# Input weights of a hybrid layer read by columns from the input in every segment, without a scratch copy

### What is the reference?

```python
h = rms_norm(x, norm1_w)
proj = jnp.einsum('bsd,dc->bsc', h, w_in)
sb_qkv, gdn_qkv, gdn_gate, gdn_a, gdn_b = jnp.split(proj, ...)
# 8 heads of stick-breaking attention on sb_qkv, 4 heads of a gated delta net on the rest
x = x + jnp.einsum('bsc,cd->bsd', mix, w_out)
x = x + peer_ffn(rms_norm(x, norm2_w), ...)   # per token: 8 heads x top 16 of 16384 experts,
                                              # u row (4 KB) dotted with the token, v row (4 KB) added
```

### What does the change do?

Before, segment 0 loads each pair's weights by columns from `w_in` (for each of 128 partitions 8 pieces of 256 floats, 1 KB) and stores the tile to the scratch tensor `d_w`, 8 KB in a run for each partition; segments 1 to 3 load it from there. Afterwards every segment loads by columns from `w_in`, and the scratch tensor, its 14 stores and their semaphores are gone. Waits on those stores go with them; GpSimd's wait before its first gather is now for the end of the first projection.

```diff
-    d_w = scratch("d_w", (NP, P, KC * 256))
...
+            def w_cols(j):
+                col = PAIR_COLS[PAIRS[j][0]] + 256 * PAIRS[j][1]
+                return w_in[0].rearrange("(k p) n -> p k n", p=P)[:, :, col:col + 256]
+
             def w_load(g, j):
...
-                if g == 0 and j >= ahead:
-                    sp.wait_ge(w_saved[slot], 16 * times)
-                if g == 0:
-                    col = PAIR_COLS[PAIRS[j][0]] + 256 * PAIRS[j][1]
-                    src = w_in[0].rearrange("(k p) n -> p k n", p=P)[:, :, col:col + 256]
-                else:
-                    src = d_w[j].rearrange("p (k c) -> p k c", k=KC)
-                sp.dma_start(w_slot(g, j), src).then_inc(w_landed[slot], 16)
-
-            def w_save(j):
-                slot, times = slot_of(0, j)
-                sp.wait_ge(w_landed[slot], 16 * (times + 1))
-                sp.dma_start(d_w[j].rearrange("p (k c) -> p k c", k=KC), w_slot(0, j)).then_inc(w_saved[slot], 16)
+                sp.dma_start(w_slot(g, j), w_cols(j)).then_inc(w_landed[slot], 16)
...
                     if n < NCH and n % 2 == 0:
-                        if g == 0:
-                            w_save(n // 2)
                         if n // 2 + ahead < NP:
...
-            for n in range(PW_FIRST):
-                sp.wait_ge(w_saved[n], 16 * len(range(n, NP, PW_FIRST)))
             sp.wait_ge(projected, NCH)
             sp.dma_start(w_q_sb, peer_w_q[0].rearrange("(k p) n -> p k n", p=P)).then_inc(wq_landed, 16)
...
             pool.wait_ge(fold_copied, 2)
-            for n in range(1, PW_FIRST - 1):
-                pool.wait_ge(w_saved[n], 16 * len(range(n, NP, PW_FIRST)))
+            pool.wait_ge(projected, NCH)
```

More of the change, by code:

```diff
@@ L428, in hybrid_layer_kernel @@
         w_landed = [sem(f"w_landed{n}") for n in range(PW_FIRST)]
-        w_saved = [sem(f"w_saved{n}") for n in range(PW_FIRST)]
         ab_landed = sem("ab_landed")
```

### What did one profiled run look like?

How to read it: one execution, slowest core, us unless ns; L and a number is a source line. 1 busy time by engine, 2 the same in 40 slices (tenths; PEclk the granted TensorE clock), 3 DMA queues, 4 the chain that set the end, 5 groups by cost and what they waited for, 6 DMA issues and landing times.

```text
span 3425.1 us, 44715 instructions
## 1 busy us (share of the span) xinstructions
PE 2346.4 (69%) x15137; PEld 1294.7 (38%) x15137; DVE 2308.4 (67%) x5581; ACT 904.6 (26%) x2550; POOL 2277.9 (67%) x2091
## 2 busy tenths in 40 slices
PE   7777646976847867768668867668757764344476
PEld 6556523654424345444244345444224420000011
DVE  3538888776788787766887787767786676444400
ACT  3323212332213222323124222324113311111122
POOL 1002775656767777776777777776777777777675
PEclk9889767988969878878778879878868885555566
DMA  7643998999999999999999999999999999999999
GB/s 231 228 155 117 308 344 311 394 380 367 355 335 399 409 390 413 409 407 407 396 373 398 410 395 413 407 408 407 405 361 397 408 394 365 403 409 409 409 402 369
DMA packets 389012, 1258.31 MB, mean 367 GB/s; under 512 B 43629, under 2 KB 92850, under 8 KB 380594
## 3 DMA queue, kind: packets, MB, share of 16 engines
q0 software_dynamic: 294912, 1073.87, 80.7%
q1 hardware_dynamic: 75442, 139.62, 11.1%
q10 hardware_dynamic: 18432, 41.95, 3.4%
HBM read 1217.50 MB, written 37.78 MB: 366 GB/s over the span
## 4 chain that ended last, share of the span: by engine, by line
POOL 23%; DVE 22%; DMA 21%; PE 19%; issue 9%; ACT 3%; DVEq 2%; ACTq 1%; SPq 0%; POOLq 0%
POOL u_ring L732 12%; DMA v_ring<-in_peer_v,idxT 12%; PE zz L1614 12%; POOL v_ring L749 10%; DVE u_ring L1168 7%; DMA u_ring<-in_peer_u,idx 6%; PE va L1614 3%; DMA u_ring<-in_peer_v,idxT 2%; PE rr L1614 1%; PE ox L1614 1%; DMA work<-d_w 1%; DVE work L1501 1%; DVE work L1444 1%; DVE work L1438 1%; DVE work L1434 1%
## 5 line engine op out<-in xcount | busy, mean ns | idle before, releaser
L732 POOL DMA_INDIRECT u_ring<-in_peer_u,idx x1024 | 1159.9, 1133 | 726.0 <-DVE work L1508 284.5
L749 POOL DMA_INDIRECT v_ring<-in_peer_v,idxT x960 | 1049.0, 1093 | 377.5 <-issue 241.2
L1168 DVE SCALAR_TENSOR_TENSOR u_ring<-u_ring,hn_t 128x1024 f32<-128x1024 f32 x896 | 1066.1, 1222 | 191.1 <-DMA u_ring<-in_peer_u,idx 185.1
L1614 PE MATMUL va<-v_ring,column 128*32 128x256 f32 x7680 | 756.7, 495 | 616.2 <-DMA v_ring<-in_peer_v,idxT 556.1
L1614 PE MATMUL zz<-work 128*128 128x256 f32 (+3 forms) x2880 | 651.7, 387 | 56.3 <-DVE work L1345 18.7
L1614 PEld LDWEIGHTS va<-v_ring,column 128*32 128x32 f32 x7680 | 193.9, 123 | 1145.0 <-DMA v_ring<-in_peer_v,idxT 906.4
L1614 PEld LDWEIGHTS zz<-work 128*128 128x128 f32 (+1 forms) x2880 | 480.1, 207 | 249.3 <-issue 136.7
L813 ACT ACTIVATE column<-onehot,wT 128x32 f32<-128x32 f32 x1024 | 285.2, 315 | 773.2 <-PE va L1614 734.1
L1168 DVE SCALAR_TENSOR_TENSOR u_ring<-u_ring,zz 128x1024 f32<-128x1024 f32 x128 | 156.2, 1221 | 170.4 <-DMA u_ring<-in_peer_u,idx 170.4
L1570 DVE TENSOR_TENSOR y_buf<-va,y_buf 128x1024 f32<-128x1024 f32 x8 | 9.8, 1221 | 172.1 <-PE va L1614 172.1
L1614 PE MATMUL rr<-work,later 128*128 128x512 f32 x144 | 94.7, 764 | 44.3 <-DVE work L1364 31.0
(11 more groups left out here) (314 smaller groups left out, 2737.0 us busy)
## 6 DMA issues: line engine op xcount, KB each, us to landing
work<-d_w SPq DMA_DIRECT2D x42, 1024.0 KB, 8.7
work<-in_w_out ACTq DMA_DIRECT2D x64, 512.0 KB, 10.0
u_ring<-in_peer_u,idx POOLq DMA_INDIRECT x1024
v_ring<-in_peer_v,idxT POOLq DMA_INDIRECT x960
work<-d_kT SPq DMA_DIRECT2D x36, 256.0 KB, 8.4
work<-d_v SPq DMA_DIRECT2D x36, 256.0 KB, 7.1
w_q_t<-in_peer_w_q SPq DMA_DIRECT2D x1, 8192.0 KB, 24.4
w_q_t<-in_w_in SPq DMA_DIRECT2D x7, 1024.0 KB, 6.0
```

The costliest lines, as they stand in the source:

```text
L732: g.indirect_dma_start(u_ring[:, n % RU, :], None, u_rows, bass.IndirectOffsetOnAxis(idx[b % 2][:, s:s + 1], 0)).then_inc(u_landed[n % RU] ...
L749: g.indirect_dma_start(v_row(n), None, v_rows, bass.IndirectOffsetOnAxis(idxT[b % 3][:, t:t + 1], 0)).then_inc(v_landed[slot] if slot < RV ...
L1168: v.scalar_tensor_tensor(u_ring[:, m % RU, :], u_ring[:, m % RU, :], 1.0, token, ALU.mult, ALU.mult, accum_out=dots[:, s:s + 1]).then_inc( ...
L1614: return t_.matmul(out_, lhsT, rhs, start=start, stop=stop, skip_group_check=True)
```

### What were the times without the change?

| | before |
|---|---|
| time, median of 3 runs | 3422.55 us (3419.77 to 3422.59) |
| span of the profiled execution | 3425.1 us |
| PE / VectorE / ScalarE / GpSimd busy | 69% / 67% / 26% / 67% |
| DMA | 1258.31 MB in 389012 packets, mean 367 GB/s |
| DMA queue of the gathers (software) | 1073.87 MB, 80.7% of 16 engines' span |
| DMA queue of SyncE's loads and stores | 139.62 MB, 11.1% |
| chain that ended last | POOL 23%, DVE 22%, DMA 21%, PE 19%, issue 9% |
| of it, DMA of the weights from scratch | 1% |

### What was expected?

The prediction took DMA engines kept full by expert-row gathers from about 330 us on as the bound. It summed 3422.5 - 5 (stores) + 39 (engine time) + 6 (waits) to about 3462 us, range 3428 to 3500.

### Did it help?

The edit cost 1.6% of the run time.

The changed kernel took 3482.22 us (median of 4 runs, 3475.28 to 3490.35) against 3422.57 us before: a ratio of 1.0157, 95% interval 1.0136 to 1.0177. The forecast was 3462 us, 3428 to 3500.

What follows compares the result with a forecast made beforehand.

Steps and rivals of the forecast that it cites:

- The DMA engines are full, so engine time moves the end: From about 330 us on, gathers fill the DMA engines (share 0.98 to 1.03), so longer weight loads move the end.
- 39 us for 44.0 MB at 299 in place of 407 GB/s: Segments 1 to 3: 42 weight loads in 1 KB pieces take 147 us of all engines instead of 108, 39 us more.
- TensorE waits, but the DMA engines go on gathering, so 6 us: Projections of segments 1 to 3: late loads cause some TensorE waits, mostly covered by continued gathering; 6 us added.
- The landing of 13 to 18 us: Weight loads among the gathers, in smaller pieces, were expected to take 13 to 18 us to landing, against 8.7 before.
- about 15 us for a pair: Time a pair has in the projections, estimated as 228 us over 14 pairs.
- 5 us gained from the stores that are gone: First projection: dropping 14 stores of 1 MB, hardly on the path, saves 5 us as stores and following load land sooner.
- The rival, small loads that fit into slack of the gathers: Loads fit between gathers waiting for ring buffers; only the first projection's saving remains, about 3415 us; chance of faster 0.08.

### Why was the prediction right on the direction and short on the size?

The main cause of the measured slowdown is that the 42 weight loads of segments 1 to 3 land later among the gathers: cut into 1,024 pieces of 1 KB in place of 128 of 8 KB, a load takes 12.1 us from its first piece to its last in place of 4.3, and TensorE waits 90.8 us for weights in place of 6.8. With the same pieces brought by two hardware queues at once the wait fell to 28.9 us and the slowdown from 1.57% to 0.56%. With loads of 8 KB pieces, merely issued one chunk later, the wait was 149.0 us and the kernel 3.2% slower. The lesser part, some 22 of 56 us by the packet times, is that small pieces use the DMA engines less well.

**The DMA engines are full, so engine time moves the end: right.** A copy that nobody waits for, sized to the engine time that the change adds, cost 24.1 us, for 24 reckoned from the packet times.

**39 us for 44.0 MB at 299 in place of 407 GB/s: too large.** The rate of 299 came from the opening 12 us of the kernel, in which a 1 KB piece took 53 ns (mean) and pieces of 4 KB and a great many of 32 bytes and fewer moved beside them. The packet records give 48 ns for a piece of 1 KB and 317 ns for one of 8 KB in the projections, which is 341 and 413 GB/s on 16 engines and 23 us for the 42 loads.

**TensorE waits, but the DMA engines go on gathering, so 6 us: the step that failed.** The landing of 13 to 18 us was right: it was 16.5 us in the changed kernel (median), and 17.4 for the same loads made in 1 KB pieces from a packed copy. The waits were not "some": they came to 90.8 us, and what goes with them is about 34 us and not 6. The DMA engines did go on for most of that time, but not at the old rate: they idled 17.5 us more, and the gathers' packets took 16.5 us more. When 8 KB loads were only issued later, the DMA share of segment 1's projection fell to 0.87 from 1.00. The gathers cannot run on by themselves, since VectorE dots the u rows at fixed points of the projection's steps and frees their buffers with that: GpSimd's wait for such a buffer grew from 158.5 to 212.3 us with the change and to 272.7 with the loads issued late (to 183.8 with only the unawaited copy added). The prediction had the numbers for this at hand: two weight slots, each refilled only when its pair of column chunks has been multiplied, and about 15 us for a pair mean that a load has one pair's time to land, and a landing of 13 to 18 us uses all of it. In segment 1 a pair even had less, under 12 us, as 12 pairs lay between the first and the last load's issue, 140.4 us; the window of 228 us that the 15 us came from runs past the projection.

**5 us gained from the stores that are gone: not seen.** The first weight load of segment 1 was issued at 588.8 us after the change and at 591.8 before, but at 585.2 to 589.3 in the three variants that keep the stores. The packed copy in 1 KB pieces, stores and all, was as slow as the change (1.46% and 1.57%, with overlapping intervals).

**The rival, small loads that fit into slack of the gathers: did not happen.** (Its own saving of 5 us would give 3417.5 us and not 3415.) The bytes moved fell to 354 GB/s from 378 in segment 1's window and to 378 from 409 in segment 2's while the share stayed at 0.96 and 1.00.

That the sum came out only 20 us short is luck in part: the engine time was 16 us too large, the waits some 28 too small, and the 5 us of saving did not come.

The turns themselves can be reckoned from the packet records: 64 pieces for each of 16 engines, each followed by one gathered row, take 64 x (46 + 159) ns = 13.1 us, and 8 of 8 KB take 8 x (309 + 159) ns = 3.7 us; 12.1 and 4.3 were measured. The Trainium skill ("DMA: Bandwidth & Descriptors", section "Queues, rings and completion order") says that each DMA engine goes round robin between the queues that have work, a whole packet at a time. The traces fit that for the loads' times from first piece to last, with 8.6 us from two queues for 12.1 from one; how many pieces one turn holds they do not show, as the gathered rows for a piece were 0.70 from one queue and 0.45 from two by the medians, but 0.52 and 0.48 over all loads told apart. So the turns are the likely reason of the late landing and not a shown one; that the landing comes from the size of the pieces is shown.

### What carries over to other kernels?

Where a load shares the DMA engines with a stream of gathers, count its pieces for each engine before its bytes: from first piece to last, its time here was about that number times one own piece and one foreign one, and the depth of the prefetch must cover that and the time from issue to the first piece. A DMA share of 1.0 does not mean that a wait is free: if the stream's buffers come free at fixed points of the waiting work, the stream slows with it. A packed scratch copy, written once, paid here for pieces eight times larger; with small pieces, a second hardware queue took away about two thirds of the cost.

### What did the runs show of the hardware?

The medians of a packet's time fit one line over the sizes in the traces: 9 ns for 4 bytes, 27 for 512, 46 for 1 KB, 84 for 2 KB, 159 for 4 KB and 309 for 8 KB, about 8.5 ns and 37.6 ns for each KB. A 1 KB piece so runs at 22.3 GB/s on one engine and an 8 KB piece at 26.5. The same page of the Trainium skill, section "Specifications", puts the least transfer for line rate at 512 B. Here 1 KB was still 16% below 8 KB, and the measurement decides.

The Trainium skill ("DMA: Bandwidth & Descriptors", section "Rules for kernel authors") says that spreading DMAs over several issuing engines does not help bandwidth. Here it did help the time, 1.0157 to 1.0056: not by faster engines, as a 1 KB piece took 46 ns in both kernels, but because the load that TensorE waited for landed sooner.
